# Two-block transformer on one core: the first attention's maxima moved ahead on VectorE, its scale moved into the rope tables

## The chip, the core and the metric

The kernel runs on one core of a Trainium2 chip. The metric is the device time of one execution in microseconds. Engines are named as the profile names them: TensorE (PE, with PEld for its weight loads), VectorE (DVE), ScalarE (ACT), GpSimd (POOL) and SyncE (SP). Each runs its own list of instructions in order; semaphores hold one engine for another.

## What is computed

A block with two kinds of attention and a feed-forward part, then a second block (latent and forgetting attention, product-key experts). The change is in the attention of the first block: 512 tokens behind 16 meta tokens, so 528 keys. Cut to what matters here:

```python
qa = apply_rope(rms_norm(qa, a_q_norm_g), ang_a)      # 8 query heads of 64
ka = apply_rope(rms_norm(ka, a_k_norm_g), ang_a)      # 2 key heads
sc = einsum(qg, ka) * scale;  p = softmax(sc);  o = einsum(p, va)
# second kind: 4 heads, each of two score maps
sc = einsum("bqhjd,blhjd->bhjql", q, kb) * scale
p = softmax(sc);  w = p[:, :, 0] - lam * p[:, :, 1]
o = rms_norm(einsum("bhql,blhe->bqhe", w, vb), subln_g) * (1.0 - lam_init)
mixed = concatenate([out_a, out_b]);  x = x + mixed @ w_out
```

`scale` is 64 ** -0.5. Only the outputs of the 512 tokens are kept.

## The kernel before

The program is written out by hand, one list for each engine, with semaphores between them; no scheduler changes an order. In the first attention the work is a list of 48 heads, `pv_jobs`: for each of four tiles of 128 query rows, eight heads with one score map and then four with two, so 64 maps `s`. A map's scores (528 columns) lie in two PSUM banks, and two such pairs of banks alternate by `s % 2`.

TensorE (L1844, L1859, L1860, L1871) walks over the heads and does for head i: `scores` of i, `prob_transposes` of i-1, `values` of i-2. `scores(s)` waits for the exponential of map s-2. `prob_transposes` of a head waits for its exponential (with two maps, also for the combination), and with `pe.wait_ge(o_done, i - 1)` for the output copy of the head two before. `values` of a head waits until its transposed probabilities are copied out of PSUM by ScalarE (`pta_done`, L709) and VectorE (`ptb_done`, L1210).

VectorE does for head i: `score_max` (L1187, the row maximum out of PSUM, and L1189, which multiplies it with -SCALE), `finish_probs` (waits for the exponential; reciprocal L1195; with two maps a coefficient L1199 and the combination L1202), `meta_probs` of i-1 (L1210, a copy of the last transposed block) and `head_out` of i-2 (L1218 for 64 columns, L1222 for 128), which gives `o_done`.

ScalarE does for head i: `softmax` (L700, exponential with the row sum, `scale=SCALE`), `prob_evac` of i-1 (L709) and, where head i-2 has two maps, `sub_square` of i-2 (L715). GpSimd splits four weight chunks (L543, L545) beside it, two from map 32 on and two from map 56 on. After the last head all that follows waits for `o_done` and `mix_ready`. The rope tables (L1106) are made once, early, while TensorE projects.

Of the kernel before, what the change touches and what calls it, by code (L numbers as in the profile page):

```python
# [7 lines left out]
ALU = mybir.AluOpType  # L8
ACT = mybir.ActivationFunctionType
# [4 lines left out]
AX = mybir.AxisListType  # L14
# [7 lines left out]
HALF = KEYS // 2  # L22
# [4 lines left out]
SCALE = HD ** -0.5  # L27
# [52 lines left out]
def build(nc, wst, wada, x_in, meta_in, cols_in, rowsa_in, rowsb_in, rope_in, const_in, pos_in,  # L80
          subk_in, peer_u, peer_v, out):
    ctx = ExitStack()
    with ctx:
        def sb(name, shape, dt=F32):
            return ctx.enter_context(nc.sbuf_tensor(name, shape, dt))

        def sem(name):
            return ctx.enter_context(nc.semaphore(name))

        def cut(arena, at, *dims):  # L90

            n = int(np.prod(dims))
            v = arena[:, at:at + n]
            if len(dims) == 2:
                return v.rearrange("p (a b) -> p a b", a=dims[0])
            if len(dims) == 3:
                return v.rearrange("p (a b c) -> p a b c", a=dims[0], b=dims[1])
            return v

        def over(ap, n):  # L100

            return ap.unsqueeze(len(ap.shape)).broadcast_to([*ap.shape, n])

        def each(ap, n):

            return ap.unsqueeze(1).broadcast_to([ap.shape[0], n, *ap.shape[1:]])

        ps = ctx.enter_context(nc.psum_tensor("ps", [P, 8, 512], F32))
# [37 lines left out]
        rope = cut(r2, 3200, 8, 5, HD)  # L146
# [9 lines left out]
        ropec = cut(r2, 9856, 4, 5, HD)  # L156
        ropeg = cut(r2, 11136, 8, HD)
# [4 lines left out]
        sst = sb("sst", [P, 4, 64])  # L162
# [13 lines left out]
        def halves(name, byte, n):  # L176
# [125 lines left out]
        s_ready, max_ready, exp_done, comb_done, pt_ready, pta_done, ptb_done, av_ready, o_done = (  # L302
            sem(n) for n in ("s_ready", "max_ready", "exp_done", "comb_done", "pt_ready", "pta_done",
                             "ptb_done", "av_ready", "o_done"))
# [81 lines left out]
        pv_jobs = []  # L386
# [6 lines left out]
        NPV = len(pv_jobs)  # L393
# [207 lines left out]
        def _(act):  # L601
# [94 lines left out]
            def softmax(s):  # L696
                act.wait_ge(max_ready, s + 1)
                if s >= 4:
                    act.wait_ge(pt_ready, pv_of[s - 4] + 1)
                act.activation(prob[:, s % 4, 0:KEYS].rearrange("p (a b) -> p a b", a=2),  # L700
                               ps[:, 2 * (s % 2):2 * (s % 2) + 2, 0:HALF], ACT.Exp, scale=SCALE,
                               bias=sst[:, 1, s:s + 1], accum_out=sst[:, 2, s:s + 1])
                act.drain().then_inc(exp_done, 1)

            def prob_evac(p):
                act.wait_ge(pt_ready, p + 1)
                if p >= 2:
                    act.wait_ge(av_ready, p - 1)
                act.activation(probT[:, p % 2, 0:512], ps[:, 4 + p % 2, :], ACT.Copy).then_inc(pta_done, 1)  # L709

            def sub_square(i):
                t, _, n, h = pv_jobs[i]
                if n == 2:
                    act.wait_ge(o_done, i + 1)
                    act.activation(sqo[:, 0:P], mixed[:, t, 512 + P * h:512 + P * h + P], ACT.Square, bias=zero[:],  # L715
                                   accum_out=ost[:, 0, 4 * t + h:4 * t + h + 1])
                    act.drain()

            def sub_root(lo, hi):
                act.activation(ost[:, 1, 4 * lo:4 * hi], ost[:, 0, 4 * lo:4 * hi], ACT.Sqrt,  # L720
                               bias=eps[:], scale=1 / 128).then_inc(sub_rms, 1)

            for i in range(NPV + 1):
                if i < NPV:
                    _, s, n, _ = pv_jobs[i]
                    for j in range(n):
                        softmax(s + j)
                if i >= 1:
                    prob_evac(i - 1)
                if i >= 2:  # L730
                    sub_square(i - 2)

            sub_root(0, T - 1)
            sub_square(NPV - 1)
            sub_root(T - 1, T)
# [78 lines left out]
            for j in range(9 * T):  # L814
                n, t = in2_jobs[j]
# [57 lines left out]
            for t in range(T):  # L873
# [14 lines left out]
                if t >= 1:  # L888
# [6 lines left out]
                               scale=1 / MLA_QK).then_inc(mq_rms, 1)  # L895
# [7 lines left out]
            for i in range(T * HEADS2 + 1):  # L903
                if 2 <= i < T * HEADS2:
                    exp_unit(i)
                if i >= 1:
# [4 lines left out]
                    n = (u // HEADS2 + 1) * P  # L911
# [86 lines left out]
            for t in range(DT):  # L998
                for c in range(NCH):
                    n = t * NCH + c  # L1000
# [26 lines left out]
            for i in range(NE):  # L1027
                s = 2 * (i + AHEAD)
# [17 lines left out]
        def _(v):  # L1046
# [56 lines left out]
            v.wait_ge(rope_in_s, 48)  # L1103
            for kind in range(4):
                for sw in range(2):
                    v.tensor_tensor(rope[:, 2 * kind + sw], ropec[:, 2 * (kind // 2) + sw],  # L1106
                                    each(ropeg[:, 2 * kind + sw, :], 5), ALU.mult)
            v.drain()

            def pj_reduce(j):  # L1110
# [73 lines left out]

            def score_max(s):
                v.wait_ge(s_ready, s + 1)
                v.tensor_reduce(sst[:, 0, s:s + 1], ps[:, 2 * (s % 2):2 * (s % 2) + 2, 0:HALF], AX.XY, ALU.max)  # L1187
                v.drain()
                v.tensor_scalar(sst[:, 1, s:s + 1], sst[:, 0, s:s + 1], -SCALE, None, ALU.mult).then_inc(max_ready, 1)  # L1189

            def finish_probs(i):

                t, s, n, h = pv_jobs[i]
                v.wait_ge(exp_done, s + n)
                v.reciprocal(sst[:, 3, s:s + n], sst[:, 2, s:s + n])  # L1195
                v.drain()
                if n == 2:
                    c = 4 * t + h
                    v.tensor_scalar(coef[:, c:c + 1], sst[:, 2, s:s + 1], sst[:, 3, s + 1:s + 2], neglam[:, 1:2],  # L1199
                                    ALU.mult, ALU.mult)  # L1200
                    v.drain()
                    v.scalar_tensor_tensor(out=prob[:, s % 4, 0:KEYS], in0=prob[:, (s + 1) % 4, 0:KEYS], scalar=coef[:, c:c + 1],  # L1202
                                           in1=prob[:, s % 4, 0:KEYS], op0=ALU.mult, op1=ALU.add)
                    v.drain().then_inc(comb_done, 1)

            def meta_probs(i):
                v.wait_ge(pt_ready, i + 1)
                if i >= 2:
                    v.wait_ge(av_ready, i - 1)
                v.tensor_copy(probT[:, i % 2, 512:640], ps[:, 6 + i % 2, 0:P]).then_inc(ptb_done, 1)  # L1210

            def head_out(i):
                t, s, n, h = pv_jobs[i]
                v.wait_ge(av_ready, i + 1)
                o = P
                if n == 1:
                    o += 64 * (h // 4)
                    v.tensor_scalar(mixed[:, t, 64 * h:64 * h + 64], ps[:, 6 + i % 2, o:o + 64], sst[:, 3, s:s + 1], None,  # L1218
                                    ALU.mult).then_inc(o_done, 1)
                else:  # L1220
                    at = 512 + P * h
                    v.tensor_scalar(mixed[:, t, at:at + P], ps[:, 6 + i % 2, o:o + P], sst[:, 3, s:s + 1], None,  # L1222
                                    ALU.mult).then_inc(o_done, 1)

            def sub_norm(t):

                o = mixed[:, t, 512:D].rearrange("p (h d) -> p h d", h=4)
                v.wait_ge(sub_rms, 1 + (t == T - 1))
                v.reciprocal(ost[:, 2, 4 * t:4 * t + 4], ost[:, 1, 4 * t:4 * t + 4])
                v.drain()  # L1230
                v.tensor_tensor(o, o, over(ost[:, 2, 4 * t:4 * t + 4], P), ALU.mult)
                v.drain()
                v.scalar_tensor_tensor(out=o, in0=o, scalar=1.0 - LAM_INIT,
                                       in1=each(rowsa[:, 0:P], 4), op0=ALU.mult, op1=ALU.mult).then_inc(mix_ready, 1)

            for i in range(NPV + 2):
                if i < NPV:
                    _, s, n, _ = pv_jobs[i]
                    for j in range(n):
                        score_max(s + j)  # L1240
                if i < NPV:
                    finish_probs(i)
                if 1 <= i <= NPV:
                    meta_probs(i - 1)
                if i == NPV + 1:
                    sub_norm(0)
                if i >= 2:
                    head_out(i - 2)
            sub_norm(1)
            mixed_low(0, 0, h_lo)  # L1250
            sub_norm(2)
# [41 lines left out]
            for f in range(NF):  # L1293
# [10 lines left out]
                for g in range(2):  # L1304
                    if f == gate_at[g] - 1:
                        scale = mod[:, 24 * g + KD:24 * g + 2 * KD]
# [77 lines left out]
            for k in range(17):  # L1384
# [7 lines left out]
                if k >= 1:  # L1392
                    q = k - 1
                    n, t = 3 + q // T, q % T
# [244 lines left out]
            for t in range(DT):  # L1639
                v.wait_ge(slot_ready, t + 1)  # L1640
                for c in range(NCH):
                    n = t * NCH + c
# [98 lines left out]
            for i in range(NE):  # L1741
                s = 2 * (i + AHEAD)
# [617 lines left out]
```

## Time and profile before

| what | us |
|---|---|
| median of 3 runs (lowest, highest) | 2617.98 (2613.21, 2618.77) |
| the profiled execution | 2618.59 |
| its span | 2616.8 |
| busy: TensorE, VectorE, ScalarE | 2496.9, 1751.8, 960.8 |
| mean granted clock of TensorE | 0.988 of full speed |

Busy time is the sum over an engine's instructions in the span; a matmul's end is modelled. The time in brackets at the end of a row is what the engine stood idle ahead of it, with the instruction that released it.

### The profile page before, as it was taken

What the parts mean: (1) busy time and instruction counts of PE and PEld (TensorE: products, weight loads), DVE (VectorE), ACT (ScalarE), POOL (GpSimd) and SP (SyncE); (2) the same over time, 40 slices, a digit from 0 to 9 for tenths busy, and PEclk for the clock granted to TensorE, in tenths of its full rate; (3) what the DMA queues carried; (4) which work ended last, traced back from release to release, by engine and by line L of the source; (5) the groups of instructions that cost most, each with busy time, mean ns of one, the idle gap of its engine ahead of it and who ended that gap; (6) DMA issues with size and microseconds to landing.
All of it is one profiled execution on the core that took longest, in us unless ns stands there. A gap on an engine that the chain in (4) does not pass through costs nothing.

```text
span 2616.8 us, 37978 instructions
## 1 busy us (share of the span) xinstructions
PE 2496.9 (95%) x13765; PEld 2142.5 (82%) x13765; DVE 1751.8 (67%) x3865; ACT 960.8 (37%) x1723; POOL 378.3 (14%) x353
## 2 busy tenths in 40 slices
PE   8998889999999988999999999999999999999998
PEld 6777778777778956784588989899899989999987
DVE  5536556553226556557899987878878787877765
ACT  3325532122223545511255553333333333333332
POOL 1000120110000000100000012333233333332300
PEclk9999989999999998999999999999999999999999
DMA  4110005663222210022024477888778887887764
GB/s 187 65 49 1 1 1 201 221 222 122 87 89 81 81 63 19 1 82 88 17 73 169 170 266 261 298 283 287 274 268 279 292 281 271 286 287 257 262 200 153
DMA packets 123512, 431.43 MB, mean 165 GB/s; under 512 B 11697, under 2 KB 36529, under 8 KB 111169
## 3 DMA queue, kind: packets, MB, share of 16 engines
q1 hardware_dynamic: 74768, 241.20, 26.6%
q0 software_dynamic: 47520, 186.14, 20.3%
q8 instruction: 112, 1.84, 0.3%
q10 hardware_dynamic: 1040, 1.67, 0.2%
q14 instruction: 72, 0.58, 0.1%
HBM read 399.61 MB, written 29.36 MB: 164 GB/s over the span
## 4 chain that ended last, share of the span: by engine, by line
PE 72%; DVE 18%; ACT 3%; issue 3%; DVEq 2%; ACTq 1%; DMA 1%
PE ps L2223 18%; PE ps L2196 16%; PE ps L1949 10%; PE ps L1902 7%; PE ps L1806 5%; PE ps L1988 5%; DVE r L1649 4%; PE ps L2182 3%; DVE r L1645 2%; ACT r L700 1%; PE ps L2121 1%; PE ps L2066 1%; PE ps L2131 1%; PE ps L1871 1%; DVE r L1202 1%
## 5 line engine op out<-in xcount | busy, mean ns | idle before, releaser
L2196 PE MATMUL ps<-hd_hi,uT_hi 128*128 128x384 f32 x1024 | 349.8, 342 | 0.8 <-ACT uT_lo L951 0.7
L2196 PE MATMUL ps<-hd_hi,uT_lo 128*128 128x384 f32 x1024 | 346.4, 338 | 0.0
L2196 PE MATMUL ps<-hd_lo,uT_hi 128*128 128x384 f32 x1024 | 346.2, 338 | 0.0
L2223 PE MATMUL ps<-v_hi,ew_hi 128*128 128x512 f32 x768 | 319.3, 416 | 3.9 <-DVE ew_lo L1622 3.1
L2223 PE MATMUL ps<-v_hi,ew_lo 128*128 128x512 f32 x768 | 303.1, 395 | 0.0
L2223 PE MATMUL ps<-v_lo,ew_hi 128*128 128x512 f32 x768 | 301.6, 393 | 0.0
L1602 DVE TENSOR_TENSOR uT_lo<-ps,uT_hi 128x512 fp32r<-128x512 f32 x204 | 140.6, 689 | 145.2 <-ACT uT_hi L924 145.2
L924 ACT ACTIVATE uT_hi<-ps 128x512 fp32r<-128x512 f32 x256 | 152.1, 595 | 190.6 <-PE ps L2182 190.5
L2196 PEld LDWEIGHTS ps<-hd_hi,uT_lo 128*128 128x128 f32 x1024 | 192.5, 188 | 11.0
L2196 PEld LDWEIGHTS ps<-hd_hi,uT_hi 128*128 128x128 f32 x1024 | 192.5, 188 | 9.6 <-ACT uT_lo L951 1.4
L596 POOL DMA_INDIRECT big<-peer_u,r x128 | 145.1, 1134 | 334.1 <-DVE r L1706 310.1
L2196 PEld LDWEIGHTS ps<-hd_lo,uT_hi 128*128 128x128 f32 x1024 | 192.4, 188 | 0.0
L596 POOL DMA_INDIRECT big<-peer_v,r x128 | 143.6, 1122 | 335.6 <-DVE big L1716 325.6
L1607 DVE TENSOR_TENSOR v_lo<-r,v_hi 128x1024 fp32r<-128x1024 f32 x128 | 156.8, 1225 | 38.5 <-ACT v_hi L931 38.5
L1716 DVE SCALAR_TENSOR_TENSOR big<-big,r 128x1024 f32<-128x1024 f32 x128 | 164.4, 1284 | 13.3 <-DMA big<-peer_v,r 1.3
L2223 PEld LDWEIGHTS ps<-v_hi,ew_lo 128*128 128x128 f32 x768 | 144.5, 188 | 32.4
L2223 PEld LDWEIGHTS ps<-v_hi,ew_hi 128*128 128x128 f32 x768 | 144.8, 189 | 30.1 <-DVE v_lo L1607 5.8
L2223 PEld LDWEIGHTS ps<-v_lo,ew_hi 128*128 128x128 f32 x768 | 145.4, 189 | 24.7
L1174 DVE TENSOR_TENSOR w_lo<-big,w_hi 128x2048 fp32r<-128x2048 f32 x42 | 96.0, 2290 | 102.5 <-ACT w_hi L693 102.5
L1706 DVE CUSTOM_DVE_ANT_0 big<-big,r 128x1024 f32<-128x1024 f32 x128 | 155.5, 1218 | 3.4 <-DMA big<-peer_u,r 3.4
L2182 PE MATMUL ps<-const,r 128*128 128x128 f32 x1024 | 153.1, 272 | 2.4 <-DVE uT_lo L1602 2.4
L1806 PE MATMUL ps<-big 128*128 128x256 f32 (+1 forms) x656 | 150.7, 385 | 0.3 <-issue 0.3
(352 smaller groups left out, 5243.1 us busy)
## 6 DMA issues: line engine op xcount, KB each, us to landing
big<-wst SPq DMA_DIRECT2D x70, 1024.0 KB, 4.9
r<-peer_u SPq DMA_DIRECT2D x128, 512.0 KB, 6.7
r<-peer_v SPq DMA_DIRECT2D x128, 512.0 KB, 4.8
r<-wada POOLq DMA_DIRECT2D x48, 512.0 KB, 4.7
gd<-big POOLq DMA_DIRECT2D x24, 1024.0 KB, 8.6
big<-gd SPq DMA_DIRECT2D x32, 768.0 KB, 9.5
x<-x_in SPq DMA_DIRECT2D x4, 512.0 KB, 6.8
xd<-x SPq DMA_DIRECT2D x4, 512.0 KB, 10.2
```

The costliest lines, as they stand in the source:

```text
L596: pool.indirect_dma_start(rows[n % RW], None, table, bass.IndirectOffsetOnAxis(ap=idx[:, n:n + 1], axis=0)).then_inc(got[n % RW], 16)
L924: act.activation(uT_hi[:, s % 2], ps[:, in_bank(s), :].rearrange("p (k n) -> p k n", k=KD // 2), ACT.Copy).then_inc(u_hi_done, 1)
L1602: v.tensor_tensor(uT_lo[:, s % 2], ps[:, in_bank(s), :].rearrange("p (k n) -> p k n", k=KD // 2), uT_hi[:, s % 2].bitcast(F32), ALU.subtra ...
L1607: v.tensor_tensor(v_lo[:, i % VR, :], vraw[:, i % VR, :], v_hi[:, i % 2, :].bitcast(F32), ALU.subtract).then_inc(v_lo_done, 1)
L1706: v.tensor_tensor_reduce(out=urows[n % RW], in0=urows[n % RW], in1=h2, scale=1.0, scalar=0.0, op0=ALU.mult, op1=ALU.add, accum_out=dots[:, ...
L1716: v.scalar_tensor_tensor(out=yacc[:, n % 2, :], in0=vrows[n % RW], scalar=wts[:, n:n + 1], in1=yacc[:, n % 2, :], op0=ALU.mult, op1=ALU.ad ...
L1806: mm = pe.matmul(ps[0:r, bank, 0:w], hT[:, k, t * P:t * P + r], wt[:, k, 0:w], start=(k == 0), stop=(k == KD - 1))
L1902: mm = pe.matmul(ps[:, bank, 0:256], h[:, k, t * P:(t + 1) * P], w[:, k, :], start=(k == 0 and i == 0), stop=(k == KD - 1 and i == 2))
L1949: mm = pe.matmul(ps[:, 2 * (f % 2) + u, lo:hi], w[:, k, u, :], h[:, k, lo:hi], start=(k == 0 and i == 0), stop=(k == KD - 1 and i == 2))
L2182: mm = pe.matmul(ps[:, in_bank(s), P * k:P * k + P], uraw[:, j % UR, at:at + P], ident, is_transpose=True, start=(k == 0 or alone), stop=( ...
L2196: mm = pe.matmul(ps[:, acc_bank(j), 0:DN], w[:, k, :], h[:, KD // 2 * half + k, :], start=(half == 0 and k == 0 and i == 0), stop=(half == ...
L2223: mm = pe.matmul(ps[:, 2 + 2 * t + half, :], w[:, P * t:P * t + P], vv[:, 512 * half:512 * half + 512], start=(i == 0 and n == 0), stop=(i ...
```

## The change

The maximum is taken with its sign turned in the reduction itself, so the scaling instruction goes, and the scale of the scores goes into the query tables of the rope instead of the exponential. VectorE's list is written in another order: in the iteration of head i the maximum of head i+1 stands ahead of the low transposes of i-1 and the output of i-2 where head i has one map, and `finish_probs(i)` behind them; where head i has two maps, `finish_probs(i)` stands first and the maximum of i+1 behind it. ScalarE takes the square of a head one head later.

```diff
--- before.py
+++ after.py
@@ -698,7 +698,7 @@
                 if s >= 4:
                     act.wait_ge(pt_ready, pv_of[s - 4] + 1)
                 act.activation(prob[:, s % 4, 0:KEYS].rearrange("p (a b) -> p a b", a=2),
-                               ps[:, 2 * (s % 2):2 * (s % 2) + 2, 0:HALF], ACT.Exp, scale=SCALE,
+                               ps[:, 2 * (s % 2):2 * (s % 2) + 2, 0:HALF], ACT.Exp,
                                bias=sst[:, 1, s:s + 1], accum_out=sst[:, 2, s:s + 1])
                 act.drain().then_inc(exp_done, 1)
 
@@ -727,9 +727,10 @@
                         softmax(s + j)
                 if i >= 1:
                     prob_evac(i - 1)
-                if i >= 2:
-                    sub_square(i - 2)
-
+                if i >= 3:
+                    sub_square(i - 3)
+
+            sub_square(NPV - 2)
             sub_root(0, T - 1)
             sub_square(NPV - 1)
             sub_root(T - 1, T)
@@ -1103,8 +1104,9 @@
             v.wait_ge(rope_in_s, 48)
             for kind in range(4):
                 for sw in range(2):
-                    v.tensor_tensor(rope[:, 2 * kind + sw], ropec[:, 2 * (kind // 2) + sw],
-                                    each(ropeg[:, 2 * kind + sw, :], 5), ALU.mult)
+                    v.scalar_tensor_tensor(out=rope[:, 2 * kind + sw], in0=ropec[:, 2 * (kind // 2) + sw],
+                                           scalar=1.0 if kind % 2 else SCALE, in1=each(ropeg[:, 2 * kind + sw, :], 5),
+                                           op0=ALU.mult, op1=ALU.mult)
             v.drain()
 
             def pj_reduce(j):
@@ -1184,9 +1186,8 @@
 
             def score_max(s):
                 v.wait_ge(s_ready, s + 1)
-                v.tensor_reduce(sst[:, 0, s:s + 1], ps[:, 2 * (s % 2):2 * (s % 2) + 2, 0:HALF], AX.XY, ALU.max)
-                v.drain()
-                v.tensor_scalar(sst[:, 1, s:s + 1], sst[:, 0, s:s + 1], -SCALE, None, ALU.mult).then_inc(max_ready, 1)
+                v.tensor_reduce(sst[:, 1, s:s + 1], ps[:, 2 * (s % 2):2 * (s % 2) + 2, 0:HALF], AX.XY, ALU.max, negate=True)
+                v.drain().then_inc(max_ready, 1)
 
             def finish_probs(i):
 
@@ -1233,19 +1234,31 @@
                 v.scalar_tensor_tensor(out=o, in0=o, scalar=1.0 - LAM_INIT,
                                        in1=each(rowsa[:, 0:P], 4), op0=ALU.mult, op1=ALU.mult).then_inc(mix_ready, 1)
 
+            def job_max(i):
+
+                _, s, n, _ = pv_jobs[i]
+                for j in range(n):
+                    score_max(s + j)
+
+            job_max(0)
             for i in range(NPV + 2):
-                if i < NPV:
-                    _, s, n, _ = pv_jobs[i]
-                    for j in range(n):
-                        score_max(s + j)
-                if i < NPV:
+                scored = i + 1 < NPV and pv_jobs[i][2] == 1 and True
+                if scored:
+                    job_max(i + 1)
+                elif i < NPV:
                     finish_probs(i)
+                    if i + 1 < NPV and pv_jobs[i][2] == 2:
+                        job_max(i + 1)
                 if 1 <= i <= NPV:
                     meta_probs(i - 1)
                 if i == NPV + 1:
                     sub_norm(0)
                 if i >= 2:
                     head_out(i - 2)
+                if scored:
+                    finish_probs(i)
+                elif i + 1 < NPV and pv_jobs[i][2] == 1:
+                    job_max(i + 1)
             sub_norm(1)
             mixed_low(0, 0, h_lo)
             sub_norm(2)
```

TensorE's list, the same before and after, in a stretch of heads with one map (rows of before; the bracket holds the semaphores that a row waits for; r and ps are SBUF and PSUM):

```order
L1844 MATMUL ps<-r 128x264 [waits exp_done]
L1844 MATMUL ps<-r 128x264
L1859 MATMUL ps<-const,r 128x128 [waits ptb_done,o_done,pta_done,exp_done]
L1859 MATMUL ps<-const,r 128x128 x3
L1860 MATMUL ps<-const,r 128x128
L1871 MATMUL ps<-r 128x128 [waits o_done,ptb_done,pta_done]
L1871 MATMUL ps<-r 128x128 x4
L1844 MATMUL ps<-r 128x264 [waits exp_done]
```

The transposes stand between the scores and the values of the head before and wait for `o_done`. VectorE's list beside it, before:

```order
L1187 TENSOR_REDUCE sst<-ps 128x1 [waits s_ready]
L1189 TENSOR_SCALAR sst<-sst 128x1
L1195 RECIPROCAL sst<-sst 128x1 [waits exp_done]
L1210 COPY r<-ps 128x128 [waits av_ready,pt_ready]
L1218 TENSOR_SCALAR r<-ps,sst 128x64 [waits av_ready]
L1187 TENSOR_REDUCE sst<-ps 128x1 [waits s_ready]
L1189 TENSOR_SCALAR sst<-sst 128x1
L1195 RECIPROCAL sst<-sst 128x1 [waits exp_done]
L1210 COPY r<-ps 128x128 [waits av_ready,pt_ready]
```

and of the changed kernel, at the same place:

```order
L1189 TENSOR_REDUCE sst<-ps 128x1 [waits s_ready]
L1211 COPY r<-ps 128x128 [waits av_ready,pt_ready]
L1219 TENSOR_SCALAR r<-ps,sst 128x64 [waits av_ready]
L1196 RECIPROCAL sst<-sst 128x1 [waits exp_done]
L1189 TENSOR_REDUCE sst<-ps 128x1 [waits s_ready]
L1211 COPY r<-ps 128x128 [waits av_ready,pt_ready]
L1219 TENSOR_SCALAR r<-ps,sst 128x64 [waits av_ready]
L1196 RECIPROCAL sst<-sst 128x1 [waits exp_done]
```

The reciprocal with its wait for the exponential has left the place between a maximum and the copy behind it; the wait for `s_ready` now stands directly ahead of the copy and the output. The stretch of heads with two maps, on VectorE, before:

```order
L1187 TENSOR_REDUCE sst<-ps 128x1 [waits s_ready]
L1189 TENSOR_SCALAR sst<-sst 128x1
L1187 TENSOR_REDUCE sst<-ps 128x1 [waits s_ready]
L1189 TENSOR_SCALAR sst<-sst 128x1
L1195 RECIPROCAL sst<-sst 128x2 [waits exp_done]
L1199 TENSOR_SCALAR coef<-sst,neglam 128x1
L1202 SCALAR_TENSOR_TENSOR r<-r,coef 128x528
L1210 COPY r<-ps 128x128 [waits av_ready,pt_ready]
L1218 TENSOR_SCALAR r<-ps,sst 128x64 [waits av_ready]
```

and in the changed kernel:

```order
L1196 RECIPROCAL sst<-sst 128x2 [waits exp_done]
L1200 TENSOR_SCALAR coef<-sst,neglam 128x1
L1203 SCALAR_TENSOR_TENSOR r<-r,coef 128x528
L1189 TENSOR_REDUCE sst<-ps 128x1 [waits s_ready] x2
L1211 COPY r<-ps 128x128 [waits av_ready,pt_ready]
L1219 TENSOR_SCALAR r<-ps,sst 128x64 [waits av_ready]
```

The combination stands ahead of the two maxima of the next head, and the copy and the output stand behind them; before, they stood between the combination and those maxima.

## Rows read from the trace of the kernel before

**Rows 1.** The page, its first line.
```profile
span 2616.8 us, 37978 instructions
```
**Rows 2.** Timeline of TensorE, one-score heads: start, length, instruction [idle before].
```profile
226.13 1.06 PE L1844 MATMUL ps<-r 128*128 128x264 f32 x4
227.07 0.63 PE L1859 MATMUL ps<-const,r 128*128 128x128 f32 x4
...
229.98 0.63 PE L1859 MATMUL ps<-const,r 128*128 128x128 f32 x4 [0.15 <-DVE r L1218]
...
230.55 1.28 PE L1871 MATMUL ps<-r 128*128 128x128 f32 x10
231.67 1.06 PE L1844 MATMUL ps<-r 128*128 128x264 f32 x4
```
**Rows 3.** Timeline of TensorE, two-score heads.
```profile
253.47 0.63 PE L1859 MATMUL ps<-const,r 128*128 128x128 f32 x4 [0.99 <-DVE r L1218]
...
258.24 0.63 PE L1859 MATMUL ps<-const,r 128*128 128x128 f32 x4 [1.06 <-DVE r L1222]
```
**Rows 4.** Groups by line from 180.9 to 350 us: busy, mean ns, idle before.
```profile
L1859 PE MATMUL ps<-const,r 128*128 128x128 f32 x188 | 30.2, 284 | 25.6 <-DVE r L1222 11.9 <-DVE r L1218 11.0 <-ACTq L703 2.3
```
**Rows 5.** Timeline of VectorE, the same one-score heads.
```profile
227.22 0.71 DVE L1187 TENSOR_REDUCE sst<-ps 128x1 f32<-128x528 f32 x1 [0.29 <-PE ps L1844]
228.01 0.15 DVE L1189 TENSOR_SCALAR sst<-sst 128x1 f32<-128x1 f32 x1
229.04 0.16 DVE L1195 RECIPROCAL sst<-sst 128x1 f32<-128x1 f32 x1 [0.88 <-ACTq L703]
229.35 0.29 DVE L1210 COPY r<-ps 128x128 f32<-128x128 f32 x1
229.56 0.27 DVE L1218 TENSOR_SCALAR r<-ps,sst 128x64 f32<-128x64 f32 x1
```
**Rows 6.** Timeline of ScalarE, there.
```profile
228.20 0.70 ACT L700 ACTIVATE r<-ps,sst 128x528 f32<-128x528 f32 x1 [0.74 <-DVE sst L1189]
```
**Rows 7.** Lines L1106 and L1233 by themselves, and TensorE's timeline beside L1106.
```profile
L1106 DVE TENSOR_TENSOR r<-r x8: 481/483/485, 21.4 to 24.2; 128x320 f32<-128x320 f32 x8
...
L1233 DVE SCALAR_TENSOR_TENSOR r<-r,rowsa x4: 692/693/693, 357.7 to 365.6; 128x512 f32<-128x512 f32 x4
...
21.07 16.98 PE L1806 MATMUL ps<-big 128*128 128x256 f32 x64
```
**Rows 8.** Timeline of VectorE, two-score heads.
```profile
256.59 0.77 DVE L1202 SCALAR_TENSOR_TENSOR r<-r,coef 128x528 f32<-128x528 f32 x1
257.54 0.29 DVE L1210 COPY r<-ps 128x128 f32<-128x128 f32 x1 [0.19 <-issue]
257.75 0.34 DVE L1222 TENSOR_SCALAR r<-ps,sst 128x128 f32<-128x128 f32 x1
```
**Rows 9.** Timeline of TensorE, scores of head 3 and of the last head.
```profile
185.71 1.06 PE L1844 MATMUL ps<-r 128*128 128x264 f32 x4
...
343.09 2.01 PE L1844 MATMUL ps<-r 128*128 128x264 f32 x8
```
**Rows 10.** Timelines of GpSimd and VectorE around 338 us.
```profile
335.49 4.53 POOL L545 TENSOR_TENSOR w_lo<-big,w_hi 128x2048 fp32r<-128x2048 f32 x1
...
337.59 2.99 DVE L1202 SCALAR_TENSOR_TENSOR r<-r,coef 128x528 f32<-128x528 f32 x1
```
**Rows 11.** Timeline of TensorE, the last two heads.
```profile
350.93 0.81 PE L1859 MATMUL ps<-const,r 128*128 128x128 f32 x4 [2.91 <-DVE r L1222]
...
351.75 3.78 PE L1871 MATMUL ps<-r 128*128 128x128 f32 x20
```
**Rows 12.** TensorE behind two long waits; a window: us, PE, PEld, DVE, ACT, POOL, clock, DMA.
```profile
220.22 0.63 PE L1859 MATMUL ps<-const,r 128*128 128x128 f32 x4 [2.01 <-DVE r L1222]
...
305.30 0.63 PE L1859 MATMUL ps<-const,r 128*128 128x128 f32 x4 [2.01 <-DVE r L1222]
...
220.00:226.00 6.00, 5.79 (x33) 5.30 (x34) 2.50 (x8) 3.15 (x9) 0.00 (x0) 0.72 0.00 0
```

## The prediction

> **What bounds the kernel now.** I read the page first: the span is 2616.8 us [rows 1], and the run around it took 2618.59 us, 0.6 us above the median of the runs (2617.98). The chain of waits then leads through the first attention, where nothing is loaded or streamed: TensorE, VectorE and ScalarE hand one head's work to each other. Everything that the change touches, but for the eight table products, lies in this stage, and all later work waits for its end. So a microsecond there is a microsecond of the run.
>
> The timeline of TensorE in a stretch of one-score heads [rows 2] shows one step: scores (226.13), transposes of the head before (227.07), values of the head before that, next scores. Two steps take 231.67 - 226.13 = 5.54 us, 2.77 each. Its own work is 0.94 (scores to transposes, 227.07 - 226.13) + 0.57 (transposes to values, 230.55 - 229.98) + 1.12 (values to scores, 231.67 - 230.55) = 2.63 us. So TensorE is idle for 0.14 us in a step: it is nearly the bound. In a stretch of two-score heads [rows 3] the step is 258.24 - 253.47 = 4.77 us against 2.63 + 0.94 = 3.57 of own work; there the idle time before the transposes, about 1.06 us, is real. The grouped lines say the same for the stage: the transposes waited 25.6 us before 188 instructions, 22.9 of it for VectorE's L1222 and L1218 [rows 4].
>
> The reader is to see in [rows 2, 5] which VectorE instruction ends the wait: the transposes at 229.98 start behind L1218, which copies the output of the head two earlier (229.56). That is `pe.wait_ge(o_done, i - 1)` in `prob_transposes`. VectorE's row of a head is now: maximum, its scaling, wait for the exponential, reciprocal, low transposes, head output.
>
> **The change part by part.**
> *The scaling instruction.* L1189 goes from 64 maxima. The exponential now starts 0.98 us behind the maximum (227.22 to 228.20 [rows 5, 6]); without the 0.15 us instruction it would be some 0.05 behind a drained maximum.
> *The tables.* Eight products of 128x320, 483 ns each, run from 21.4 to 24.2 us, beside the first products of the projection, which keep TensorE busy from 21.07 for 16.98 us [rows 7]. The three-operand form on 128x512 took 692 ns [rows 7], 1.35 ns a column, so 433 ns on 320 columns; I take no difference. Were they 0.2 us longer each, 1.6 us would still lie under the first projection.
> *The squares.* One ACTIVATE per two-score head moves behind the next head. At the end two stand in a row instead of one, behind an evacuation that itself waits for transposes, and the last square waits for VectorE's output of head 46 in both orders. I take nothing.
> *The order on VectorE.* This is the large part. In both orders the maximum of head i+1 needs TensorE's scores of i+1. Behind it in the queue there now stand the low transposes of i-1 and the output of i-2. But TensorE's list is not changed: scores(i+1), transposes(i), values(i-1), scores(i+2), and the transposes of i wait for the output of i-2, the values of i-1 for the low transposes of i-1. Before, both were done while TensorE was busy with scores(i+1). Now neither can begin before scores(i+1) have ended and the maximum has been taken. The overlap of maximum and TensorE is lost: a ring from scores through the maximum to scores.
>
> The ring of a one-score step, from one start to the next, in rows: scores to maximum 1.09 (226.13 to 227.22 [rows 2, 5]); maximum to the copy of the low transposes, between 0.79 (the next VectorE instruction started that far behind it, 227.22 to 228.01 [rows 5]) and 0.89 (its 0.71, and the 0.18 that the copy at 257.54 stood behind the end of L1202 at 257.36 [rows 8], where a drain, an increment and waits come between, as they will here). I take 0.88, since that sequence is the nearer one. Copy to output 0.21 (229.35 to 229.56 [rows 5]); output to transposes 0.42 (229.56 to 229.98 [rows 2, 5]), or 0.49 for an output of 128 columns (257.75 to 258.24 [rows 3, 8]); then 0.57 and 1.12. Sum 4.29 us against 2.77.
> The Trainium skill, on the page VectorE: DVE Perf Modes, section The DRAIN you can't avoid, measures that a semaphore between VectorE instructions adds nothing to the flush that is there anyway. By that rule the second link is 0.79 and not 0.88, the step 4.20 us and the run about 4 us shorter (2660).
>
> A step with two scores starts its second score 0.94 later; the second maximum starts 0.94 + 1.09 = 2.03 behind the first score (the first maximum has left VectorE at 1.97), so the step is 4.29 + 0.94 = 5.23 us. Its combination is not late: the second exponential starts at about 2.03 + 0.93 = 2.96 and ends 0.84 later (228.20 to 229.04 [rows 5, 6]), and reciprocal, coefficient and L1202 take some 1.6 us (their copy at 257.54 minus L1202's start is 0.95 [rows 8]); 5.4 us, while the next maximum can't start before 5.23 + 1.09. The exponentials don't bind scores(i+2) either.
>
> *The sum.* The ring needs an output of the head two before, so it holds from the scores of head 3 on. From there to the scores of head 47, the last, are 44 steps: 29 with one score and 15 with two, and 12 of them have the wide output. 29 x 4.29 + 15 x 5.23 + 12 x 0.07 = 203.7 us. The same stretch took 343.09 - 185.71 = 157.4 us before [rows 9]: +46.3. Two corrections. GpSimd's split of a weight chunk ran at 335.49 for 4.53 us, and L1202 beside it took 2.99 us [rows 10] instead of 0.77 [rows 8], and it did so once more just before; the measured 157.4 holds that. In the new order 0.9 us of such a stretch has slack, and I leave 1.5 us of it on the ring. The end: from the scores of head 47 to the transposes of 47 it was 350.93 - 343.09 = 7.84 us [rows 9, 11]; in the new order 0.94 + 1.09 + 0.88 + 0.21 + 0.49 = 3.61 to the transposes of 46, then 0.57 + about 1.3 until the values of 45 are out, and 0.09 + 0.49: 6.06, so -1.8. Together +46.0: 2618.59 + 46.0 = 2664.6, less the 0.6 between that run and the median: **2664 us**.
>
> **The rivals.**
> *Low clock.* TensorE would now wait some 1.6 us in every step and work 61% of it (2.63 of 4.29). Of this clock the trace shows that a wait of 2.01 us at 220.22 was followed by a stretch of 0.72 mean granted clock, at 1.2 GHz for part of it, and that the same wait before 305.30 was not: its transposes took 0.63 us again [rows 12]. Waits of about 1.06 us in each of many steps never did it [rows 3]. At the low level transposes took 0.82 and values 1.89 us (20 in 3.78) [rows 11] instead of 0.57 and 1.12, and scores at most double their 1.09. A low step costs 0.25 + 0.77 + up to 1.1, about 2.0 us more. If a third of the 44 steps were low, that is 15 x 2.0 = +30 us: 2694; all of them, 2752. The Trainium skill's page TensorE: Matmul & The Clock Gate, section on psum-queue depth-cycling, says that short idle times between groups of matmuls are enough to make the clock swing. By that rule this rival comes true; the trace speaks for it once and against it once. Chance 0.13.
> *Everything hides (faster).* The maximum is ahead of the wait, the exponential comes early, and TensorE never waits: steps of 2.63 and 3.57, 32 x (2.77 - 2.63) + 16 x (4.77 - 3.57) = 4.5 + 19.2, less 24 us: 2594. It would hold if scores(i+1) were done before VectorE reaches their maximum, that is if TensorE ran a step ahead. The ring says that it can't: scores(i+1) stand behind transposes(i-1) and values(i-2) in its queue, and it decides from the point where the output of i-2 no longer lies behind that maximum. Chance 0.04.
> *Only the small instruction counts.* If the order did not matter, 0.13 us less before each of 48 exponentials, 6 us at most, of which TensorE's own 2.63 us leave the one-score steps about half: 2614. Chance 0.04; with a quarter of it within the 0.2% (5.2 us) that a measurement here tells from no change, another 0.02 for nothing at all.
> *A smaller ring.* If the wait for the output did not bind but only that for the low transposes, the values would follow the maximum directly: 1.09 + 0.88 + 0.29 + 0.15 + 1.12 = 3.53 us, 44 x 0.76 = 33 us less than forecast, 2631. It needs `o_done` to be met early; the queue has it behind the same maximum. Chance 0.03.
>
> **How the numbers follow.** The ring as computed has 0.74. Its own range goes by the second link (0.79: -4 us), by the end and the stretched L1202 (2 us either way) and by a few steps at the low clock, of 2 us each: 2657 to 2672. With part of the low-clock rival, and a little below, the range is 2652 to 2690. Slower by over 0.2%: 0.74 + 0.13 + 0.03 + 0.02 for mixtures = 0.92; same 0.03; faster 0.05.
>
> **What the changed profile would show.** The transposes' idle time in the stage goes from 25.6 to some 70 us, released by the head outputs. Scores start every 4.2 to 4.3 us in one-score stretches and every 5.2 to 5.3 in the others. VectorE waits for the scores before nearly every maximum and no longer for exponentials, and ScalarE starts an exponential 0.85 to 0.95 us behind its maximum. The stage ends near 400 us. I am wrong if the maximum follows scores that ended long before, if the transposes wait for exponentials, or if the mean granted clock of the stage comes down towards the 0.72 of [rows 12].

## The result and the profile after

The changed kernel takes 2661.52 us (median of 4 runs, 2661.18 to 2662.05) against 2617.5 us; the ratio is 1.017, with an interval of 1.015 to 1.019. The forecast was 2664 us, slower, in a range of 2652 to 2690. The span is 2659.4 us, 42.6 us above [rows 1].

First the timeline of VectorE in the changed kernel, one-score heads (the rows that answer to [rows 5]; L1189 maximum, L1211 copy, L1219 output):

```profile
184.96 0.71 DVE L1189 TENSOR_REDUCE sst<-ps 128x1 f32<-128x528 f32 x1 [2.36 <-PE ps L1857]
189.20 0.71 DVE L1189 TENSOR_REDUCE sst<-ps 128x1 f32<-128x528 f32 x1 [2.86 <-PE ps L1857]
190.09 0.29 DVE L1211 COPY r<-ps 128x128 f32<-128x128 f32 x1 [0.19 <-issue]
190.30 0.28 DVE L1219 TENSOR_SCALAR r<-ps,sst 128x64 f32<-128x64 f32 x1
190.52 0.16 DVE L1196 RECIPROCAL sst<-sst 128x1 f32<-128x1 f32 x1
```

Then that of TensorE, one-score heads, two-score heads and the end (the rows that answer to [rows 2, 3, 9, 11]; L1857 scores, L1872 transposes, L1884 values):

```profile
183.87 1.06 PE L1857 MATMUL ps<-r 128*128 128x264 f32 x4
...
188.10 1.06 PE L1857 MATMUL ps<-r 128*128 128x264 f32 x4
190.72 0.63 PE L1872 MATMUL ps<-const,r 128*128 128x128 f32 x4 [1.56 <-DVE r L1219]
...
191.30 1.28 PE L1884 MATMUL ps<-r 128*128 128x128 f32 x10
192.41 1.06 PE L1857 MATMUL ps<-r 128*128 128x264 f32 x4
...
264.53 0.63 PE L1872 MATMUL ps<-const,r 128*128 128x128 f32 x4 [1.56 <-DVE r L1219]
...
269.72 0.63 PE L1872 MATMUL ps<-const,r 128*128 128x128 f32 x4 [1.56 <-DVE r L1219]
...
382.69 1.95 PE L1857 MATMUL ps<-r 128*128 128x264 f32 x8
...
388.86 1.95 PE L1857 MATMUL ps<-r 128*128 128x264 f32 x8
392.44 0.63 PE L1872 MATMUL ps<-const,r 128*128 128x128 f32 x4 [1.63 <-DVE r L1223]
...
394.82 0.63 PE L1872 MATMUL ps<-const,r 128*128 128x128 f32 x4 [0.54 <-DVE r L1223]
...
395.40 2.40 PE L1884 MATMUL ps<-r 128*128 128x128 f32 x20
```

A step is the time from one head's scores to the next head's. A one-score step is 192.41 - 188.10 = 4.31 us, where it was 2.77, and a two-score step 269.72 - 264.53 = 5.19. Read the wait in brackets: 1.56 us before the transposes of every head, released by the output of the head two earlier, and that output stands right behind a maximum that itself waited 2.86 us for TensorE's scores. The two engines wait for each other in turn. The chain of waits of the changed kernel shows the same as one closed ring:

```profile
188.27 0.91 PE ps L1857 x4
189.20 0.71 DVE sst L1189
190.09 0.29 DVE r L1211
190.38 0.20 DVE r L1219
190.59 0.14 issue
190.72 0.63 PE ps L1872 x4
...
191.46 1.12 PE ps L1884 x10
192.58 0.91 PE ps L1857 x4
```

Before, such a step of the chain also held ScalarE's exponential; now it is off the chain. The groups by line say it for the stage (180.9 to 396 us; busy, mean ns, idle before), where the second row answers to [rows 4]:

```profile
L1189 DVE TENSOR_REDUCE sst<-ps 128x1 f32<-128x528 f32 x62 | 43.9, 708 | 105.9 <-PE ps L1857 105.7
...
L1872 PE MATMUL ps<-const,r 128*128 128x128 f32 x188 | 29.5, 279 | 73.0 <-DVE r L1219 49.5 <-ACTq L703 16.4 <-DVE r L1223 7.0
```

The transposes waited 73.0 us where they had waited 25.6. These are 47.4 us more, and that is the loss. A warning on reading: 16.4 us of it are put down to ScalarE, in the steps with a wait of 1.62 us. The rows of such a step, VectorE's and then TensorE's, show the wide output at 232.75 and the transposes 0.49 us later, the link of [rows 3, 8]; ScalarE had long been done.

```profile
232.75 0.34 DVE L1223 TENSOR_SCALAR r<-ps,sst 128x128 f32<-128x128 f32 x1
```

```profile
233.24 0.63 PE L1872 MATMUL ps<-const,r 128*128 128x128 f32 x4 [1.63 <-ACTq L703]
```

### The profile page after: what moved, and what is told of

Read it like the earlier page. It is cut to its first block, busy times and chain, and to the rows that moved or that the text cites. A ratio compares the mean times of both kernels' runs of the same rounds, so it can differ in the third digit from the quotient of the medians.

```text
span 2659.4 us, 37914 instructions
## 1 busy us (share of the span) xinstructions
PE 2493.4 (94%) x13765; PEld 2138.3 (80%) x13765; DVE 1740.7 (65%) x3801; ACT 959.7 (36%) x1723; POOL 379.0 (14%) x353
## 3 DMA queue, kind: packets, MB, share of 16 engines
q8 instruction: 112, 1.84, 0.3%
## 4 chain that ended last, share of the span: by engine, by line
PE 79%; DVE 13%; issue 2%; ACT 2%; DVEq 2%; DMA 1%; ACTq 1%; POOL 0%; SPq 0%
PE ps L2236 18%; PE ps L2209 16%; PE ps L1962 9%; PE ps L1915 7%; PE ps L1819 5%; PE ps L2001 4%; PE ps L2195 3%; PE ps L1857 2%; PE ps L2271 2%; PE ps L1884 2%; PE ps L2134 1%; DVE r L1662 1%; DVE sst L1189 1%; PE ps L1872 1%; PE ps L2079 1%
```

## The experiments

All are timed against the kernel before on the same chip; the chip differs between some of the experiments. Three dots in a diff or a view mark lines left out. Where a theory speaks of the ring, it is the one above: scores, maximum, what stands behind it, transposes, values, scores.

**1. VectorE's old order, all other edits kept.**

```diff
...
-                if scored:
-                    job_max(i + 1)
-                elif i < NPV:
+                if i < NPV:
+                    _, s, n, _ = pv_jobs[i]
+                    for j in range(n):
+                        score_max(s + j)
+                if i < NPV:
                     finish_probs(i)
...
```

(`job_max` and its calls behind `finish_probs` and `head_out` go too.)

> All of the change but VectorE's order, which is that of the kernel before. Ring theory (the 44 us are lost because the copy and the output stand behind the next maximum, so that TensorE waits for its own next scores): steps are 2.63 to 2.8 us (one score) and about 4.55 us (two scores) again, and the exponential starts 0.21 us earlier behind its maximum than before (0.77 for 0.98), so some 4 to 6 us below before: about 2612 us. Rival 1, the drained increment, the sign in the reduction or the tables cost the time: it stays near 2660 us. Rival 2, the earlier exponential is worth nothing since TensorE bounds: 2617 us.

Measured: 2611.15 us, ratio 0.997 (0.996 to 0.998). With VectorE's old order the whole loss is gone: the order is the loss, and the other edits together gain 6 us.

**2. The new order alone, in the kernel before.** The diff is that of `job_max` and its loop in the change; nothing else of the change is in.

> The kernel before with VectorE's new order alone: scaling instruction, scale in the exponential and early squares stay. Ring theory: the scaling instruction stands in the ring, so each of 44 steps is 0.05 to 0.1 us longer than in the changed kernel (4.36 for 4.30), 3 us; and the early square, which now waits for an output behind the next maximum, holds up ScalarE's next exponential where a block of eight one-score heads begins, 3 times about 1.2 us and once at the end: about 2670 us. Rival 1 (the other edits cost the time): about 2618 us. A rival for the squares (hidden as the prediction had it): 2664 us.

Measured: 2670.52 us, ratio 1.020 (1.018 to 1.023). The order loses about as much in the old kernel (53 us) as in the new (50). Run 2 holds the early squares of run 6 and the scaling besides, and is still 6 us below run 6: its granted clock stayed at 1.00 in most of the stage (0.91 from 260 to 300 us), that of run 6 did not. So the 9 us above the changed kernel are not split here into squares, scaling and clock.

**3. Nothing behind a maximum that TensorE waits for.**

```diff
...
+                if i < NPV and pv_jobs[i][2] == 1:
+                    meta_low(i - 1)
+                    out_of(i - 2)
                     job_max(i + 1)
...
+                    finish(i)
+                else:
+                    meta_low(i - 1)
+                    out_of(i - 2)
+                    finish(i)
                     job_max(i + 1)
```

(`meta_low`, `out_of` and `finish` are `meta_probs`, `head_out` and `finish_probs` with the bounds of i.)

> The changed kernel with another order on VectorE: copy of head i-1 and output of i-2 first, then for a one-score head the maximum of i+1 and the wait for its exponential behind it; for a two-score head the combination first, then the maxima of i+1. Ring theory: nothing that TensorE waits for stands behind a maximum, so one-score steps are TensorE's own 2.63 us; in two-score steps copy and output no longer stand between the combination and the transposes, so they go from 4.7 to about 4.1 us. 32 x 0.14 + 16 x 0.6 plus the early exponential: some 15 to 20 us below before, 2600 us. Rival, that a maximum ahead of the wait for an exponential is what costs: the one-score steps stay at 4.3 us and the time is above 2640 us.

Measured: 2599.34 us, ratio 0.993 (0.991 to 0.996): the fastest version of the study, 18 us below before, and 62 us below the changed kernel with the same instructions in another order. Timeline of TensorE in this kernel (L1865 scores, L1880 transposes):

```profile
205.68 0.63 PE L1880 MATMUL ps<-const,r 128*128 128x128 f32 x4 [0.34 <-issue]
...
209.73 0.63 PE L1880 MATMUL ps<-const,r 128*128 128x128 f32 x4 [0.32 <-issue]
...
218.03 1.06 PE L1865 MATMUL ps<-r 128*128 128x264 f32 x4
...
220.58 1.06 PE L1865 MATMUL ps<-r 128*128 128x264 f32 x4
```

One-score steps are 220.58 - 218.03 = 2.55 us without a wait, TensorE's own work; the two-score step shown is 209.73 - 205.68 = 4.05. A maximum ahead of the wait for an exponential is good where the copy and the output stand ahead of it.

**4 and 5. Which of the two instructions behind the maximum binds.** In run 4 the output stands ahead of the maximum and the copy behind it; in run 5 the reverse. Here is the one-score branch, against run 3, first of run 4 and then of run 5. In the two-score branch of both, `finish` comes first, as in the changed kernel.

```diff
-                    meta_low(i - 1)
                     out_of(i - 2)
                     job_max(i + 1)
+                    meta_low(i - 1)
```

```diff
                     meta_low(i - 1)
-                    out_of(i - 2)
                     job_max(i + 1)
+                    out_of(i - 2)
```

> The changed kernel with the output of head i-2 ahead of the maximum of i+1, and the copy for the values still behind it. Ring theory: the transposes no longer wait for the maximum, the values do: scores to maximum 1.09, to copy 0.90, copy 0.29 and 0.15 to the values, 1.12 to the next scores: 3.55 us in one-score steps and 4.5 in two-score ones, about 33 us below the changed kernel: 2628 us. Rival, that any maximum between two of TensorE's waits costs the same: 2660 us.

> The changed kernel with the copy for the values ahead of the maximum of i+1 and the output of i-2 still behind it. Ring theory: the transposes still wait for the output, only the copy's 0.21 us leaves the ring: 1.09 + 0.90 + 0.42 + 0.57 + 1.12 = 4.10 us for 4.30, 44 x 0.2 = 9 us below the changed kernel: 2652 us. If the values' wait were the one that binds, it would be about 2628 us, as the order with the output first.

Measured: 2633.74 us with the output first and 2653.89 us with the copy first, ratios 1.006 (1.004 to 1.009) and 1.013 (1.011 to 1.015). Timelines of TensorE, first of run 4 (L1892 values), then of run 5:

```profile
227.13 1.35 PE L1892 MATMUL ps<-r 128*128 128x128 f32 x10 [0.78 <-issue]
...
230.70 1.35 PE L1892 MATMUL ps<-r 128*128 128x128 f32 x10 [0.78 <-issue]
```

```profile
241.61 0.63 PE L1880 MATMUL ps<-const,r 128*128 128x128 f32 x4 [1.30 <-DVE r L1219]
...
245.65 0.63 PE L1880 MATMUL ps<-const,r 128*128 128x128 f32 x4 [1.30 <-DVE r L1219]
```

Steps of 3.57 us, the wait now before the values, and of 4.04 us, still before the transposes. Worked out beforehand were 3.55 and 4.10 us: each instruction that leaves the ring takes its link with it. Run 4 as a whole came out 6 us above the 2628 us expected: in its trace the attention begins 1.7 us later than in the changed kernel, and three steps are long (4.53 us for 3.57, and 5.39 and 6.91 for 4.46 at the end).

**6. The squares a head earlier again, in the changed kernel.**

```diff
-                if i >= 3:
-                    sub_square(i - 3)
+                if i >= 2:
+                    sub_square(i - 2)
```

> The changed kernel with the squares of a head one head earlier again, as before the change. Theory: the square waits for an output that now stands behind the next maximum, and ScalarE's next exponential stands behind it. Inside a stretch this has slack; where a block of one-score heads begins it costs about 1.2 us, three times, and some 1 to 2 us at the end: 2665 to 2667 us. As the prediction had it (squares hidden in both orders): 2661.5 us.

Measured: 2676.68 us (2672.24 to 2680.52), 15 us above the changed kernel: more than either theory had. ScalarE in this kernel, groups from 183 to 396 us, and TensorE where a block of one-score heads begins and one head later (L1871 transposes):

```profile
L715 ACT ACTIVATE r<-r,zero 128x128 f32<-128x128 f32 x12 | 4.8, 402 | 37.4 <-DVE r L1222 37.4
```

```profile
230.00 0.63 PE L1871 MATMUL ps<-const,r 128*128 128x128 f32 x4 [2.63 <-DVE r L1222]
...
234.37 0.63 PE L1871 MATMUL ps<-const,r 128*128 128x128 f32 x4 [1.63 <-DVE r L1222]
```

The square holds ScalarE's queue while it waits for an output, and the first step of the block is 1.0 us longer (a wait of 2.63 for 1.62), as expected. In the second of the three blocks the wait is 3.74 us, since the combination of the head before, slow there (1.88 us), now lies in the path too. Most of the rest is the clock, which was 1.00 in the changed kernel. TensorE behind that wait, and a window over it (us, busy, clock, DMA share, GB/s):

```profile
287.82 1.09 PE L1871 MATMUL ps<-const,r 128*128 128x128 f32 x4 [3.74 <-DVE r L1222]
...
294.64 1.08 PE L1871 MATMUL ps<-const,r 128*128 128x128 f32 x4 [1.63 <-DVE r L1222]
...
313.80 0.63 PE L1871 MATMUL ps<-const,r 128*128 128x128 f32 x4 [1.56 <-DVE r L1218]
```

```profile
287.00:311.00 24.00, 18.37 (x71) 0.50 0.00 0
```

A clock of 0.50 is 1.2 GHz, and transposes take 1.09 us for 0.63. It lasted through steps with the very waits, 1.63 and 1.56 us, that the changed kernel has at the full clock; such a step took 6.82 us (scores at 291.04 and 297.86) for 4.37. Run 2 has the same wait of 3.74 us and was back at the full clock with its next transposes. From the first scores to the last, run 6 took 227.0 us in this execution and the changed kernel 212.8. Of the 14.2 us more, 4.1 are the first steps of the three blocks (1.0, 2.1 and 1.0) and the other 10.1 are steps at the low clock. Behind the last scores the last square costs 2.2 us more (8.12 us to the last transposes for 5.96). So the squares by themselves cost about 6 us here, and the clock about 10. This execution (2680.52 us) is the slowest of the four; how much the clock took in the others isn't shown.

**7 and 8. Every maximum twice**, in the changed kernel and in the order of run 3. The first of the two writes a column that nothing reads:

```diff
+                v.tensor_reduce(sst[:, 0, s:s + 1], ps[:, 2 * (s % 2):2 * (s % 2) + 2, 0:HALF], AX.XY, ALU.max, negate=True)
                 v.tensor_reduce(sst[:, 1, s:s + 1], ps[:, 2 * (s % 2):2 * (s % 2) + 2, 0:HALF], AX.XY, ALU.max, negate=True)
```

> The changed kernel with each of the 64 maxima taken twice, the first into a column that nothing reads (added work alone). Ring theory: the second 0.79 us stands in full in the ring: 29 steps x 0.79, and 15 steps of two scores x about 1.5, some 47 us: 2709 us. A theory in which VectorE has room (65% busy or less in the stage) and only single waits matter: under 2670 us.

> Each maximum twice in the order with copy and output ahead of the maxima. Ring theory: in one-score steps VectorE's work, 2 x 0.8 + 0.2 + 0.2 + 0.3, still lies under TensorE's 2.63, so they grow by 0.1 us at most; two-score steps grow by 1.4 to 1.5 us (there VectorE is in the ring). 16 x 1.45 + a few: +26 us over the same order with single maxima. Rival, that a maximum costs its length wherever it stands: 64 x 0.79 = +50 us.

Measured: 2750.56 us, 89 us above the changed kernel, and 2622.92 us, 23.6 us above run 3. The same 64 instructions cost nearly four times as much in one order as in the other. But 89 is not 47. Timeline of TensorE in run 7 (L1858 scores, L1873 transposes, L1885 values), and windows (us, busy, clock, DMA share, GB/s):

```profile
245.72 0.66 PE L1873 MATMUL ps<-const,r 128*128 128x128 f32 x4 [2.24 <-ACTq L703]
...
246.38 2.34 PE L1885 MATMUL ps<-r 128*128 128x128 f32 x10
248.51 1.60 PE L1858 MATMUL ps<-r 128*128 128x264 f32 x4
252.35 0.63 PE L1873 MATMUL ps<-const,r 128*128 128x128 f32 x4 [2.24 <-ACTq L703]
```

```profile
220.00:260.00 40.00, 24.96 (x135) 0.87 0.00 1
260.00:300.00 40.00, 26.21 (x124) 0.75 0.00 1
```

The values took 2.34 us instead of 1.28: TensorE was at 1.2 GHz for much of each step, which is 252.35 - 245.72 = 6.63 us long. The low-clock rival of the prediction, which did not come true in the changed kernel, is here.

**9 and 10. Is it the clock?** Run 9 is run 7 with added work on TensorE, in time in which it waits; run 10 has a smaller dose on VectorE (`ps[:, 2 * (s % 2), 0:HALF]`, one bank of the two, for the additional maximum).

```diff
                     for j in range(n):
                         scores(s + j)
+                    if i >= 3:
+                        pe.wait_ge(pta_done, i - 2)
+                        for _ in range(8):
+                            pe.transpose(ps[:, 4 + (i - 1) % 2, 0:P], ident, ident)
```

> The changed kernel with every maximum taken twice, and between a head's scores and the wait of its transposes eight transposes of the identity on TensorE, into the bank that the real transposes overwrite (added work in time that TensorE otherwise waits: 8 x about 0.12 = 0.9 us of the 2.2). Clock theory: the 41 us by which the doubled maximum came out above its 2709 us are TensorE at 1.2 GHz, into which it falls when it waits 2.2 us in each step; with the fillers the wait is 1.3 us, the granted clock of the stage stays at 1.00 though TensorE does more, and the time is 2705 to 2715 us. Rival, that a second read of the scores by VectorE costs more than its length in the ring: the time stays at 2750 us.

> The changed kernel with an additional maximum over one of a map's two banks (264 columns, about 0.36 us), into a column that nothing reads. TensorE then waits about 1.93 us in a one-score step, between the 1.56 of the changed kernel (clock at 1.00) and the 2.24 with the doubled maximum (0.71 to 0.87). By the ring alone: 29 x 0.36 + 15 x 0.66 = 20 us above the changed kernel, 2682 us. If the clock falls here too: some 2700 us and a mean granted clock of the stage below 0.95.

Measured: 2701.02 us for run 9, 49.5 us below run 7 with more work in it (and 4 us below the range expected), and 2712.94 us (2707.29 to 2725.93) for run 10, which is above run 9 though its additional maxima are half as wide. Run 9, TensorE (L1897 are the fillers) and a window:

```profile
245.46 0.63 PE L1873 MATMUL ps<-const,r 128*128 128x128 f32 x4 [1.37 <-ACTq L703]
...
247.16 1.06 PE L1858 MATMUL ps<-r 128*128 128x264 f32 x4
248.05 1.04 PE L1897 MATMUL ps<-const 128*128 128x128 f32 x8
250.45 0.63 PE L1873 MATMUL ps<-const,r 128*128 128x128 f32 x4 [1.37 <-ACTq L703]
```

```profile
260.00:300.00 40.00, 28.90 (x205) 1.00 0.00 1
```

Run 10, the same:

```profile
252.25 0.63 PE L1873 MATMUL ps<-const,r 128*128 128x128 f32 x4 [1.97 <-ACTq L703]
...
252.83 2.07 PE L1885 MATMUL ps<-r 128*128 128x128 f32 x10
```

```profile
260.00:300.00 40.00, 27.28 (x134) 0.79 0.00 1
```

With the fillers the step is 250.45 - 245.46 = 4.99 us, which is the changed kernel's 4.37 with a wide output and 0.63 for the second maximum, and the clock stands at 1.00. So the excess of run 7 was the clock, not the second read of the scores. The expectation of run 7, the ring alone, was 2709 us. That is 8 more than run 9 took, since a second maximum directly behind the first starts 0.63 us later and not 0.79.

## Why the prediction was right

*The ring.* It is confirmed by its place (the waits; 73.0 us before the transposes for some 70 forecast), its dose (run 7 with run 9) and by taking it apart (runs 1, 3, 4, 5). The link from maximum to copy, for which I took 0.88 between 0.79 and 0.89, is 190.09 - 189.20 = 0.89 in one-score steps. The rule of the Trainium skill that I had weighed against it (VectorE: DVE Perf Modes, The DRAIN you can't avoid: a semaphore adds nothing) gave 0.79 here; the trace does not agree in this place, where a drain, an increment and waits for other engines come between. Which of these adds the 0.10 us isn't separated.
*The sum.* From the scores of head 3 to those of the last head it is 388.86 - 183.87 = 204.99 us, forecast 203.7 + 1.5. The stretched combination (L1202, in the changed kernel L1203) costs the last step about 1.0 us (388.86 - 382.69 = 6.17 for 5.20), where 1.5 was left for it. From the last scores to the last transposes it is 394.82 - 388.86 = 5.96 us, forecast 6.06.
*The 2.5 us too many* lie outside the ring. Between the two profiled executions it was 46.0 us forecast and 42.6 measured. The scores of head 3 start 1.84 us earlier than [rows 9], and the last values took 2.40 us at the full clock instead of 3.78 [rows 11]. The first is chance, not the change: in the traces of this case the attention starts anywhere from 174.6 to 177.9 us, at 177.7 in run 4, which has the new tables, and at 175.9 in run 2, which has the old ones. The second is the clock with its sign turned: it was 1.00 from 183 to 396 us in the changed kernel, while before it had come down in places, 0.72 from 220 to 226 us [rows 12], 0.77 from 332 to 336 us and 0.67 from 352 to 356 us, where the last values ran. The prediction had neither; without these two it would have been 42.6 + 1.84 + 1.38 = 45.8 us.
*The scaling instruction.* The exponential starts 0.77 us behind its maximum (189.20 to 189.97), less than the 0.85 to 0.95 among the signs, though it agrees with the 0.05 behind the end of the maximum that the same prediction gave earlier. It doesn't lie in the ring, so it changed no sum. In run 1 it gains 6 us together with the scale and the squares; how much of that is its own wasn't separated.
*The squares.* "I take nothing" holds for the changed kernel, but the reason given was wrong: I looked only at the last heads. The move is what keeps the ring free of them, and without it the new order costs 15 us more (run 6), about 6 of them by the squares themselves in its profiled execution and most of the rest by the clock.
*The tables.* The three-operand form took 481 ns (median) for 483 [rows 7]; the argument held.
*The low clock.* The chance of 0.13 was for something that lay close by: a wait of 1.56 us in each step left the clock at its full level, while in run 10, with 1.90 us, it stayed up for five steps (190 to 214 us) and then fell again and again. By the rule of the Trainium skill (TensorE: Matmul & The Clock Gate, psum-queue depth-cycling) the clock would have swung in the changed kernel too; it didn't, and it did in runs 7 and 10. The price was too low: a low step costs 6.82 - 4.37 = 2.45 us (run 6), not 2.0, since transposes take 1.09 and values 2.34 us there; the rows that the prediction took for the low level were only partly at it. In the chances, the two faster rivals, less the quarter counted as same, make 0.07, where the last sum has 0.05.
*The faster rivals* fell where the prediction had put the point of decision: the output behind the maximum. Run 4 moved the output alone and gave what the rival of the smaller ring had: steps of 3.57 us for 3.53 and 2634 us for 2631. Run 3 moved the copy too, and the one-score steps went to TensorE's own work; it took 2599 us where the rival in which everything hides had 2594.

## What to carry to other kernels

An instruction that is moved ahead of a wait is also moved ahead of what other engines wait for. Before such a move, list for each instruction that it passes who waits for it, and whether the moved instruction waits, through any queue, for the same engine; if it does, an overlap has become a ring, and the ring's length can be added up from the old trace. Then, as run 3 does, put first what the busiest engine waits for, next what needs nothing new, and the wait that is longest last.

## What the runs showed of the hardware

TensorE's clock decided more than the instructions in two runs. With 1.56 us of waiting in each one-score step of 4.31 us it stayed at 2.4 GHz through the stage; in run 10, with 1.90 to 2.17 us, it was at 0.79 of full speed on average from 260 to 300 us, and in run 7, with 2.17 to 2.72 us, at 0.75. The wait in a step does not settle it alone: in run 6 one wait of 3.74 us was followed by 24 us at 1.2 GHz, though the waits behind it were 1.63 and 1.56 us again. Eight transposes of a constant in each wait brought it to 0.96 up to 260 us and to 1.00 behind that in run 9, and the kernel from 2750.6 to 2701.0 us. Extra work in an idle stretch can pay, and a small delay can cost more than twice its length: half a maximum more in run 10 should have cost 20 us by the ring and cost 51.
